# RWKV-7 pair loop: products of the two half-pairs issued alternately, own outputs behind the transition products

## The diff under test

In the levels and the mask products, both halves of a pair are issued alternately, product by product, into two banks; the waits for both halves stand ahead of both. `MT`, `RA` and `KV` alternate over the four combinations of half chunk `i` and head `hh`. `Yv` moves behind `MT` and `RA`. The list `made`, which sets banks and marks, follows. The diff:

```diff
@@ -885,13 +885,14 @@
         made += [((n, p), "act") for n in ("vT", "alT", "kapT", "betT")] + [(("bonus", p), "dve")]
         made += [((n, p, z), "dve") for n in ("LT", "L", "AK", "RK", "RB") for z in range(2)]
         for b in LEVELS[1:]:
-            for z in range(2):
-                made += [(("TT", p, b // 2, z), "act")] * (b > 2) + [(("P", p, b, z), "dve")]
+            made += [(("TT", p, b // 2, z), "act") for z in range(2)] * (b > 2)
+            made += [(("P", p, b, z), "dve") for z in range(2)]
             made += [(("T", p, b, z), "dve") for z in range(2)]
             made += [(("OA", 2 * p + i), "dve") for i in range(2) if LEVELS[2 * i + 1] == b]
         made += [(("TT", p, LEVELS[-1], z), "act") for z in range(2)]
-        made += [(("W1", p), "act"), (("nAt", p), "act"), (("U", p), "act"), (("Yv", p), "act")]
-        made += [((n, p, i), "dve") for n in ("MT", "RA", "KV") for i in range(2)]
+        made += [(("W1", p), "act"), (("nAt", p), "act"), (("U", p), "act")]
+        made += [((n, p, i), "dve") for n in ("MT", "RA") for i in range(2)] + [(("Yv", p), "act")]
+        made += [(("KV", p, i), "dve") for i in range(2)]
     n_up = marks([k for k, _ in made])
     taken = {"act": marks([k for k, w in made if w == "act"]), "dve": marks([k for k, w in made if w == "dve"])}
     taker = dict(made)
@@ -977,6 +978,23 @@
                 for x, lo, hi in (("w", 0, 32), ("a", 32, 64), ("g", 64, 128)):
                     o = begin(("lora", p, x))
                     end(MM(o[:, :], lora_w[lo:hi, p * P:(p + 1) * P], zr[lo:hi, 12, :], start=True, stop=True))
+            def both_halves(product):
+
+                for t, x in chunks:
+                    for z in range(2):
+                        mm = product(z, t, x)
+                        if (t, x) == chunks[-1]:
+                            end(mm)
+
+            def four_quarters(product):
+
+                for t in range(NT):
+                    for hh in range(2):
+                        for i in range(2):
+                            mm = product(i, t, hh)
+                            if t == NT - 1 and hh == 1:
+                                end(mm)
+
             pe.wait_ge(inverted, 1)
             for p in range(NP):
                 o = begin(("inv", p))
@@ -992,62 +1010,51 @@
                 end(MM(o[:, :], m.headsum, tmp, start=True, stop=True))
                 beta, alpha, kappa, rho = a[:, p, :], kk[:, p, :], zr[:, 4 + p, :], zr[:, p, :]
                 for n, lhs, rhs in (("LT", beta, alpha), ("L", alpha, beta), ("AK", kappa, alpha)):
+                    o = [begin((n, p, z)) for z in range(2)]
+                    both_halves(lambda z, t, x: MM(o[z][rows[x], cols(t, CH)], lhs[rows[x ^ z], tokens(t, x)],
+                                                   rhs[rows[x ^ z], tokens(t, x)], start=True, stop=True))
+                for n, lhs, rhs in (("RK", kappa, rho), ("RB", beta, rho)):
+                    o = [begin((n, p, hh)) for hh in range(2)]
+                    for t in range(NT):
+                        c = slice(t * P, (t + 1) * P)
+                        for hh in range(2):
+                            mm = MM(o[hh][:, c], lhs[rows[hh], c], rhs[rows[hh], c], start=True, stop=True)
+                            if t == NT - 1:
+                                end(mm)
+
+                def turned(b, to):
                     for z in range(2):
-                        o = begin((n, p, z))
-                        for t, x in chunks:
-                            c = tokens(t, x)
-                            mm = MM(o[rows[x], cols(t, CH)], lhs[rows[x ^ z], c], rhs[rows[x ^ z], c], start=True, stop=True)
-                        end(mm)
-                for n, lhs, rhs in (("RK", kappa, rho), ("RB", beta, rho)):
-                    for hh in range(2):
-                        r = rows[hh]
-                        o = begin((n, p, hh))
-                        for t in range(NT):
-                            c = slice(t * P, (t + 1) * P)
-                            mm = MM(o[:, c], lhs[r, c], rhs[r, c], start=True, stop=True)
-                        end(mm)
-
-                def turned(key, src, to):
-                    o = begin(key)
-                    for t, x in chunks:
-                        mm = MM(o[to(x), cols(t, CH)], src[rows[x], cols(t, CH)], m.ident_c[rows[x], :],
-                                start=True, stop=True)
-                    end(mm)
+                        wait_taken(pe, ("T", p, b, z))
+                    o = [begin(("TT", p, b, z)) for z in range(2)]
+                    both_halves(lambda z, t, x: MM(o[z][to(z, x), cols(t, CH)], Tm[rows[x], z, cols(t, CH)],
+                                                   m.ident_c[rows[x], :], start=True, stop=True))
 
                 for b in LEVELS[1:]:
-                    for z in range(2):
-                        if b > 2:
-                            wait_taken(pe, ("T", p, b // 2, z))
-                            turned(("TT", p, b // 2, z), Tm[:, z, :], lambda x: side(z, x, b))
-                        else:
+                    if b > 2:
+                        turned(b // 2, lambda z, x: side(z, x, b))
+                    else:
+                        for z in range(2):
                             wait_taken(pe, ("L", p, z))
-                        o = begin(("P", p, b, z))
-                        first = firsts(Tm[:, z, :], b)
-                        for t, x in chunks:
-                            mm = MM(o[side(z, x, b), cols(t, HALF // 2)], LT[rows[x], z, cols(t, CH)], first[rows[x], t, :, :],
-                                    start=True, stop=True)
-                        end(mm)
+                    o = [begin(("P", p, b, z)) for z in range(2)]
+                    first = [firsts(Tm[:, z, :], b) for z in range(2)]
+                    both_halves(lambda z, t, x: MM(o[z][side(z, x, b), cols(t, HALF // 2)], LT[rows[x], z, cols(t, CH)],
+                                                   first[z][rows[x], t, :, :], start=True, stop=True))
                     for z in range(2):
                         wait_taken(pe, ("P", p, b, z))
-                        if b == 2:
-                            pe.wait_ge(tt_ok, p + 1)
-                        else:
+                        if b > 2:
                             wait_taken(pe, ("TT", p, b // 2, z))
-                        o = begin(("T", p, b, z))
-                        for t, x in chunks:
-                            r = side(z, x, b)
-                            mm = MM(o[rows[x], cols(t, HALF // 2)], TT[r, z, cols(t, CH)], Pm[r, z, cols(t, HALF // 2)],
-                                    start=True, stop=True)
-                        end(mm)
+                    if b == 2:
+                        pe.wait_ge(tt_ok, p + 1)
+                    o = [begin(("T", p, b, z)) for z in range(2)]
+                    both_halves(lambda z, t, x: MM(o[z][rows[x], cols(t, HALF // 2)], TT[side(z, x, b), z, cols(t, CH)],
+                                                   Pm[side(z, x, b), z, cols(t, HALF // 2)], start=True, stop=True))
                     for i in range(2):
                         if LEVELS[2 * i + 1] == b:
                             if p + i == 0:
                                 pe.wait_ge(wo_in, 64)
                             o = begin(("OA", 2 * p + i))
                             end(out_group(nc, m, 2 * p + i, range(NP), o))
-                for z in range(2):
-                    wait_taken(pe, ("T", p, LEVELS[-1], z))
-                    turned(("TT", p, LEVELS[-1], z), Tm[:, z, :], lambda x: rows[x])
+                turned(LEVELS[-1], lambda z, x: rows[x])
                 tc = [slice(t * P, (t + 1) * P) for t in range(NT)]
                 hc = rows
                 o = begin(("W1", p))
@@ -1073,42 +1080,34 @@
                         mm = MM(o[rows[x], cols(2 * t + (x ^ z), HD)], TT[rows[x], z, cols(t, CH)], W1[rows[x], z, t, :],
                                 start=True, stop=True)
                 end(mm)
+                wait_taken(pe, ("betT", p))
+                wait_taken(pe, ("nAt", p))
+                o = [begin(("MT", p, i)) for i in range(2)]
+                four_quarters(lambda i, t, hh: MM(o[i][rows[hh], cols(t, HD)], nAt[rows[i], t, rows[hh]],
+                                                  betaE_tok[rows[i], t, rows[hh]], start=True, stop=True))
+                for hh in range(2):
+                    wait_taken(pe, ("RB", p, hh))
+                o = [begin(("RA", p, i)) for i in range(2)]
+                four_quarters(lambda i, t, hh: MM(o[i][rows[hh], cols(t, CH)], nAt[rows[i], t, rows[hh]],
+                                                  RB[rows[i], hh, tokens(t, i)], start=True, stop=True))
                 o = begin(("Yv", p))
                 for hh in range(2):
                     wait_taken(pe, ("RK", p, hh))
-                    wait_taken(pe, ("RB", p, hh))
```

(33 more changed lines are left out.)

## What the kernel has to compute

```python
def step(S, inp):
    r_t, w_t, k_t, v_t, kk_t, a_t = inp
    sa = jnp.einsum("bhij,bhj->bhi", S, kk_t)
    S = (S * w_t[:, :, None, :]
         - sa[..., None] * (kk_t * a_t)[:, :, None, :]
         + v_t[..., None] * k_t[:, :, None, :])
    return S, jnp.einsum("bhij,bhj->bhi", S, r_t)

_, y = lax.scan(step, jnp.zeros((B, H, N, N), f32), xs)
```

## Where the time went without the edit

| | before |
|---|---|
| median of 3 runs | 1669.83 us (1657.68 to 1669.94) |
| the profiled execution's own time | 1656.89 us |
| span of the profile | 1655.0 us |
| TensorE busy | 1486.0 us, 90% |
| VectorE busy | 1000.9 us, 60% |
| ScalarE busy | 667.8 us, 40% |
| stretch 444.90 to 482.70 us, one pair (the last): TensorE busy, weight loads, VectorE, ScalarE | 34.70, 28.32, 15.53, 8.29 us |

### Its profile

How to read it: one execution, slowest core, us unless ns; L and a number is a source line. 1 busy time by engine, 2 the same in 40 slices (tenths; PEclk the granted TensorE clock), 3 DMA queues, 4 the chain that set the end, 5 groups by cost and what they waited for, 6 DMA issues and landing times. The chain is left out here.

```text
span 1655.0 us, 26837 instructions
## 1 busy us (share of the span) xinstructions
PE 1486.0 (90%) x10225; PEld 981.5 (59%) x10225; DVE 1000.9 (60%) x1330; ACT 667.8 (40%) x717; POOL 275.7 (17%) x242
## 2 busy tenths in 40 slices
PE   4999988788899359999999999999999999999991
PEld 4887765377775356655655655655646645656650
DVE  3369967755544585666655656656656646746754
ACT  4333344322222253453553553544544534634620
POOL 3001210322211110211211211201202202202110
PEclk9989889799999669999999999999999999999995
DMA  4221200200000458999999999999999999999986
GB/s 134 81 73 52 64 1 6 107 3 3 3 15 26 155 215 354 418 421 421 421 414 422 402 418 419 401 420 420 401 418 418 409 405 417 418 410 411 416 340 266
DMA packets 86194, 455.80 MB, mean 275 GB/s; under 512 B 13413, under 2 KB 27806, under 8 KB 36882
## 3 DMA queue, kind: packets, MB, share of 16 engines
q1 hardware_dynamic: 77808, 437.99, 65.4%
q0 software_dynamic: 7392, 16.79, 2.6%
q10 hardware_dynamic: 930, 0.10, 0.0%
HBM read 447.23 MB, written 16.78 MB: 280 GB/s over the span
## 5 line engine op out<-in xcount | busy, mean ns | idle before, releaser
L2131 DVE TENSOR_TENSOR weights_lo<-weights_raw,weights_hi 128x2048 fp32r<-128x2048 f32 x192 | 430.4, 2288 | 144.2 <-ACT weights_hi L2058 142.5
L2058 ACT ACTIVATE weights_hi<-weights_raw 128x2048 fp32r<-128x2048 f32 x192 | 357.7, 1906 | 41.9 <-DMA weights_raw<-in_exp_w_down 28.9
L1958 PE MATMUL bank<-weights_hi,gathered_parts 128*128 128x512 f32 x1024 | 256.8, 393 | 3.0 <-DVE gathered_parts L2138 3.0
L1978 PE MATMUL bank<-weights_raw,gathered_small 128*64 128x512 f32 x1024 | 230.3, 597 | 0.0
L1958 PEld LDWEIGHTS bank<-weights_hi,gathered_parts 128*128 128x128 f32 x1024 | 192.1, 189 | 52.3 <-issue 9.4
L1900 POOL TENSOR_TENSOR small<-small 128x1 f32<-128x1 f32 x48 | 57.9, 1207 | 822.0 <-DVE out_rows L2227 582.5
L1958 PE MATMUL bank<-weights_hi,activation_parts 128*128 128x512 f32 x512 | 138.7, 415 | 19.0 <-ACT weights_hi L2058 18.7
L1978 PEld LDWEIGHTS bank<-weights_raw,gathered_small 128*64 128x64 f32 x1024 | 69.3, 137 | 129.4 <-issue 125.5
L1958 PE MATMUL bank<-weights_lo,gathered_parts 128*128 128x512 f32 x512 | 137.5, 391 | 0.0
L1958 PEld LDWEIGHTS bank<-weights_hi,activation_parts 128*128 128x128 f32 x512 | 94.7, 194 | 52.4 <-ACT weights_hi L2058 27.5
L1978 PE MATMUL bank<-weights_raw,activation_small 128*64 128x512 f32 x512 | 120.4, 602 | 0.0
(11 more groups left out here) (418 smaller groups left out, 2229.7 us busy)
## 6 DMA issues: line engine op xcount, KB each, us to landing
weights_raw<-in_exp_w_gu SPq DMA_DIRECT2D x256, 1024.0 KB, 12.4
weights_raw<-in_exp_w_down SPq DMA_DIRECT2D x128, 1024.0 KB, 12.4
ring<-in_w_in SPq DMA_DIRECT2D x13, 1024.0 KB, 5.2
weights_raw<-y_rows SPq DMA_DIRECT2D x16, 512.0 KB, 9.7
w<-in_w_out SPq DMA_DIRECT2D x4, 1024.0 KB, 8.0
h<-in_x SPq DMA_DIRECT2D x4, 512.0 KB, 5.1
xn_rows<-xh SPq DMA_DIRECT2D x4, 512.0 KB, 2.6
out<-h SPq DMA_DIRECT2D x4, 512.0 KB, 5.9
```

Of the source, the lines that this page charges most:

```text
L1958: mm = MM(o[:, :], stationary, w[:, q, c0 + j * 512:c0 + (j + 1) * 512], start=first, stop=False)
L1978: mm = MM(o[SB * i:SB * (i + 1), :], stationary, w[:, 512 * i:512 * (i + 1)], start=first, stop=False)
L2058: C(w_hi[:, s % 4, :], raw8[:, j, :], ACT.Copy).then_inc(hi_ok, 1)
L2131: V.tensor_tensor(w_lo[:, s % 4, :], raw8[:, j, :], w_hi[:, s % 4, :].bitcast(F32), ALU.subtract).then_inc(lo_ok, 1)
```

## A guess before measuring

The prediction took TensorE's stream of small products as the pair loop's longest engine, with inversion levels a TensorE-VectorE-TensorE chain. It summed 4 x (-1.8 + 0.8) + 3 to about -1 us and set 1665 us, range 1653 to 1675.

## On the chip

The edit cost 1.3% of the run time.

The changed kernel takes 1687.95 us (median of four runs, 1683.19 to 1691.91). The kernel before took 1669.62 us beside it (four runs, 1657.68 to 1669.94). The ratio is 1.0132 with a 95% interval of 1.0083 to 1.0181: slower by 0.8 to 1.8% (the two medians alone give 1.1%).

A forecast was written before the change was run, and what follows sets the result against it.

The forecast's parts named there:

- Full alternation should give about 14 to 16 ns per record: In the RWKV pair loop, small products over all quarters start 14 to 16 ns apart, not 27; 96 records take 1.4 us.
- A level goes from 2.56 to about 3.2 us: In three inversion levels, both halves end together, so the next product waits about 0.9 us, twice per level.
- The tail: End of each pair: transition products fill the 0.78 us wait for U's eviction, contribution products save some 0.7 us.
- +0.8 us per pair, and perhaps +1 more in three pairs: Inversion levels: added waits cost 0.8 us per pair net, perhaps 1 more where VectorE also does vector steps between evictions.
- Mask products save TensorE time, but VectorE's masks bound them: Mask products in each pair: TensorE time is saved, but VectorE's masks set the pace; no gain entered the sum.
- the sum itself: Whole pair loop, four pairs: 4 x (-1.8 + 0.8) + 3 = about -1 us, so no measurable change.
- The side that the prediction named for a slower end: Levels: records sharing rows or columns do not overlap, some +4 us per pair, 1686 us; slower by over 1%: 0.07.

## Review

### Why the prediction was wrong

The forecast was 1665 us, no measurable change, with a range up to 1675 us; measured were 1687.95 us, 1.3% slower (the profiled executions, from which the figures of the pair loop are read, lie 31.2 us apart). The main cause is TensorE's clock. The change makes TensorE wait for both halves' evictions twice per level of the inversion; the waits in the pair loop total 40.3 us instead of 13.5, and behind them the granted clock falls to half for about 40% of the loop (mean 0.80, before 0.98). With matmuls of no use put into the waits the clock stayed at 0.99 and the kernel took 1668.3 us instead of 1688.0; the pair loop shrank from 195.7 to 174.8 us, against 165.5 us before the change. So 20.9 of the 30.2 us that the loop had grown by hang on the clock, and the other 9.3 us are the longer chain with the spill of the added work, less what the closer packing behind the levels saves.

- "Full alternation should give about 14 to 16 ns per record": right. The trace shows 15 ns (32 records in 0.69 us, the last one 0.22 of it), against 27 ns within one half. The Trainium skill says in "TensorEngine Tiling (Array Packing)", section "Key Properties", that different tiles can load weights and multiply in parallel; the trace agrees.
- "A level goes from 2.56 to about 3.2 us": right, 3.17 us at full clock in the last pair. The waits of 0.75 and 0.63 us are the two evictions and their handovers, as summed.
- The tail (own outputs moved behind the transition products, transition and contribution products over four quarters) was to save about 1.8 us per pair: right in size. From the start of the U product to the next pair it was 6.96 us in the second pair before, and 5.20 us after. With the tail changed alone the kernel nonetheless took 0.06% more than before (interval -0.2 to +0.3%), since the output group behind the wait for the masks (VectorE's evictions of the mask products, ahead of the first T product) ran at half clock in three of four pairs (2.8, 1.7 and 1.7 us more each). With work added in that wait it took 1654.29 us instead of 1660.71, 0.6% less than the kernel before (interval 0.4 to 0.9%); part of that is the spread of the kernel before.
- "+0.8 us per pair, and perhaps +1 more in three pairs" for the levels: too small, the second step that failed. (The prediction's own terms, three levels at 0.64 us more and 1.3 us given back, make 0.6 and not 0.8; and a pair takes 41 us, not 38. Neither changes the forecast by a full microsecond.) With the clock held by added work the second pair took 3.7 us more from its first mask product to U (34.97 against 31.24 us), though that holds the 0.1 us or so that the added work spills over at each of eight waits. The forecast allowed 1 us for VectorE's vector steps between the evictions; in the first pair three waits of 1.4 to 1.7 us stand in the changed kernel's levels of size 4 and 8.
- "Mask products save TensorE time, but VectorE's masks bound them": right about the time, but put at nothing, and it was not free. The first T product of the last pair starts 10.9 us after its pair does, against 10.7 before, and the time that TensorE saved became two waits, 1.1 and 2.3 us, where one of 1.9 us stood. With only the levels put back, the clock still fell in every pair behind the wait for the masks, and the output group there took 5.0 to 5.6 us instead of 3.7.
- The step that failed first is the sum itself: it took every duration of the kernel before as fixed and added waits to it. All those durations were measured at a granted clock of 1.00, and with the change the loop ran at a mean of 0.80; eight output groups of 3.70 us became 4.80 to 6.38 us. The side that the prediction named for a slower end, products that do not overlap, did not happen; its 1686 us was near the result for another reason.

Which part of the change holds the loss is shown as well. The levels alternated alone made the kernel 2.35% slower (interval 1.9 to 2.8%), more than the whole change. Waits for both halves alone, with the order of the products untouched, made it 1.7% slower (1.2 to 2.2%) at a mean clock of 0.89; there the clock fell behind waits of 0.74 to 2.19 us and stayed at 1.00 in the levels whose waits were 0.44 and 0.55 us. With the levels put back and the rest kept it was level with the kernel before (ratio 1.0008, interval 0.9982 to 1.0034).

Open is whether the closer packing or the slightly longer waits (0.63 to 0.75 us) let the clock fall in the last levels of the changed kernel. Open too is why the clock fell behind a wait of 1.95 us in the kernel with the changed tail alone, where the kernel before, in its profiled execution, had waits of the same length in the same place and kept its clock. The tail before it is shorter there; the runs do not separate that from where the wait falls in time.

### What to carry to other kernels

Issuing small products over all four quarters nearly doubled their rate (27 to 15 ns per record), but on the chain between TensorE and VectorE that rate bought nothing, since the evictions no longer stayed hidden: even with the clock held the loop was 9.3 us longer. Keep the halves of such a chain staggered, so that one is evicted while the other is multiplied. Before a change that turns TensorE's busy time into many short waits, look at the granted clock of the stretch and price all of TensorE's work behind the waits at half clock too. To test whether a slowdown is the clock, put worthless matmuls into the waits: if the kernel gets faster by its extra work, as here by 19.7 us, it is.

### What the hardware showed that I had not expected

- Waits of 0.63 to 2.28 us, none longer, were enough to halve the clock again and again: in the changed kernel the six microseconds after a stretch with 3.61 of 6 us busy ran at 0.50. With waits of 0.55 and 0.44 us and products 27 ns apart (both halves waited for, nothing else changed) the clock stayed at 1.00 through the 24 us around the last pair's levels.
- The kernel before may itself be close to that edge. Its runs beside these experiments lay between 1656.4 and 1673.0 us, and the mean granted clock went with them: 0.944 at 1656.4 us, 0.938 at 1670.2 us, 0.933 at 1673.0 us. That the pair loop is where this clock is lost is only argued; those runs left no trace of their own.
- Extra products in a single wait per pair, with the tail changed alone, moved the kernel from 1660.71 us (1658.13 to 1663.85) to 1654.29 us (1652.19 to 1656.66).
